# Two of eight channel chunks of a depthwise convolution are computed on GpSimd, each tap as a multiplication and an addition

## What was changed

The last two chunks of each layer (6 and 7) leave the VectorE loop. GpSimd does each of their taps 1 to 30 as a multiplication into a new buffer `ptmp` and an addition onto `cv`, 120 instructions a layer, each waiting for the one that it reads from. VectorE keeps 180 taps a layer instead of 240, with smaller numbers a step, and waits for GpSimd as well before the layer norm.

```diff
-GLU_TAPS = (0, 3, 6, 6, 6, 6, 6, 6)
+POOL_CHUNKS = 2
+GLU_TAPS = (0, 3, 4, 5, 5, 5, 5, 5)
 QK_TAPS = 2
-V_TAPS = (4, 4, 4, 4)
-SCORE_TAPS = 8
-G_TAPS = (5, 4)
-MG_TAPS = (5, 4, 5, 4, 4, 4, 4, 4, 4, 1, 1, 1, 1, 1, 1, 1)
+V_TAPS = (3, 3, 3, 3)
+SCORE_TAPS = 6
+G_TAPS = (3, 3)
+MG_TAPS = (3, 3, 3, 2, 2, 2, 2, 2, 2, 1, 1, 1, 1, 1, 1, 1)
...
+        ptmp = sb("ptmp", [P, POOL_CHUNKS, T])
...
+            def last_chunks(l):
+
+                for n in range(POOL_CHUNKS * (TAPS - 1)):
+                    t, c = n // POOL_CHUNKS + 1, KC - POOL_CHUNKS + n % POOL_CHUNKS
+                    done = l * POOL_CHUNKS * (TAPS - 1) + n
+                    if t == 1:
+                        pool.wait_ge(tap0, KC * l + c + 1)
+                    if done >= POOL_CHUNKS:
+                        pool.wait_ge(pool_conv, done - POOL_CHUNKS + 1)
+                    part = ptmp[:, n % POOL_CHUNKS, :]
+                    nc.gpsimd.tensor_scalar(part, up[:, c, t:t + T], tap(l, c, t), None, ALU.mult).then_inc(pool_tap, 1)
+                    pool.wait_ge(pool_tap, done + 1)
+                    nc.gpsimd.tensor_tensor(cv[:, c, :], cv[:, c, :], part, ALU.add).then_inc(pool_conv, 1)
+            last_chunks(0)
 
             pool.wait_ge(lact, KC)
             nc.gpsimd.memset(up[:, :, 0:PAD], 0.0).then_inc(pad_zero, 1)
+            last_chunks(1)
...
-                for n in range(first, min(last, KC * taps)):
+                for n in range(first, min(last, (KC - POOL_CHUNKS) * taps)):
...
-                        last = KC * (TAPS - 1) if j == LN_MEAN else done + RO_TAPS[j]
+                        last = (KC - POOL_CHUNKS) * (TAPS - 1) if j == LN_MEAN else done + RO_TAPS[j]
...
-                        dve.wait_ge(conv, (l + 1) * KC * (TAPS - 1))
+                        dve.wait_ge(conv, (l + 1) * (KC - POOL_CHUNKS) * (TAPS - 1))
+                        dve.wait_ge(pool_conv, (l + 1) * POOL_CHUNKS * (TAPS - 1))
                         halves(cv, lsum1)
```

More of the change, by code:

```diff
@@ L243, in build @@
         sig_done, u_done = sem("sig_done"), sem("u_done")
-        tap0, conv = sem("tap0"), sem("conv")
+        tap0, conv, pool_tap, pool_conv = sem("tap0"), sem("conv"), sem("pool_tap"), sem("pool_conv")
         rot_step, qk_done = sem("rot_step"), sem("qk_done")
@@ L621, in conv_ops @@
                     else:
-                        dve.wait_ge(conv, l * KC * taps + n - 1)
+                        dve.wait_ge(conv, l * (KC - POOL_CHUNKS) * taps + n - 1)
                     nc.vector.scalar_tensor_tensor(out=cv[:, c, :], in0=up[:, c, t:t + T], scalar=tap(l, c, t),
```

## The computation

```python
def mixer(x, ...):
    hn = rmsnorm(x, norm_g)
    proj = hn @ w_in                                  # q, k, v, gates, GLU value and gate
    q, k, v, g_ret_out, glu_val, glu_gate, gate_logits = jnp.split(proj, SPLITS, axis=-1)
    ...                                               # branch A: retention over q, k, v
    u = glu_val * jax.nn.sigmoid(glu_gate)            # branch B
    u = lax.conv_general_dilated(                     # causal, depthwise, 31 taps
        u, conv_w[:, None, :], window_strides=(1,), padding=[(CONV_KERNEL - 1, 0)],
        dimension_numbers=('NWC', 'WIO', 'NWC'), feature_group_count=CONV_WIDTH) + conv_b
    u = jax.nn.silu(layernorm(u, conv_ln_g, conv_ln_b))
    branch_conv = u @ w_conv_o + b_conv_o
    gates = jax.nn.sigmoid(gate_logits + b_gate)
    g_a, g_b = jnp.split(gates, N_BRANCHES, axis=-1)
    merged = g_a * branch_ret + g_b * branch_conv
    return merged @ w_out
```

## Baseline

| | before |
|---|---|
| time, median of 3 runs | 1392.3 us (1392.29 to 1392.39) |
| span of the profiled execution | 1388.9 us |
| TensorE matmul busy | 1358.8 us, 98% |
| VectorE busy | 1100.4 us, 79% |
| ScalarE busy | 743.3 us, 54% |
| GpSimd busy | 3.4 us, 10 instructions |
| TensorE in the chain that ended last | 96% |
| convolution taps on VectorE | 480 instructions, from 32.4 to 812.8 us |

### Its profile

One profiled execution on the slowest core, in us unless ns is written; L12 is line 12 of the kernel. 1 busy time (PEld: TensorE's weight loads), 2 busy tenths in 40 slices (PEclk: granted clock), 3 DMA queues, 4 the chain that ended last, 5 costly groups with the idle time before them and its releaser, 6 DMA issues.

```text
span 1388.9 us, 25265 instructions
## 1 busy us (share of the span) xinstructions
PE 1358.8 (98%) x9782; PEld 1313.8 (95%) x9782; DVE 1100.4 (79%) x1465; ACT 743.3 (54%) x801; POOL 3.4 (0%) x10
## 2 busy tenths in 40 slices
PE   8999999999999999999999999999999999999997
PEld 8998999999999999999899999999999999999996
DVE  5999989776655555598999977668888889889886
ACT  5534435564444444543444556436666666667664
POOL 0000000000000000000000000000000000000000
PEclk9999999999999999899999999989999999999998
DMA  6656545546465655366654555555988988988870
GB/s 252 193 180 190 166 138 152 179 151 188 128 204 181 181 182 183 121 194 185 185 164 137 153 175 160 166 228 214 347 308 326 347 316 312 343 311 334 332 272 30
DMA packets 57096, 295.53 MB, mean 213 GB/s; under 512 B 6336, under 2 KB 6464, under 8 KB 44608
## 3 DMA queue, kind: packets, MB, share of 16 engines
q1 hardware_dynamic: 57024, 294.51, 63.0%
HBM read 293.44 MB, written 1.05 MB: 212 GB/s over the span
## 4 chain that ended last, share of the span: by engine, by line
PE 96%; DVE 2%; ACT 1%; DMA 0%; issue 0%; SPq 0%; DVEq 0%; ACTq 0%
PE pa L1035 14%; PE pa L1039 14%; PE pa L1036 14%; PE pa L1342 9%; PE pa L1156 6%; PE pa L1321 6%; PE pa L1322 6%; PE pa L1325 6%; PE pb L1036 2%; PE pb L1035 2%; PE pb L1039 2%; PE pa L1053 2%; PE pb L1297 1%; PE pb L1296 1%; PE pb L1179 1%; PE pa L1061 1%
## 5 line engine op out<-in xcount | busy, mean ns | idle before, releaser
L371 ACT CAST whi<-raw 128x1024 fp32r<-128x1024 f32 x290 | 303.2, 1047 | 325.6 <-PE pa L1039 227.7
L611 DVE TENSOR_TENSOR wlo<-raw,whi 128x1024 fp32r<-128x1024 f32 x290 | 353.8, 1221 | 136.1 <-ACT whi L371 132.8
L854 DVE TENSOR_TENSOR blo<-braw,bhi 128x3072 fp32r<-128x3072 f32 (+1 forms) x98 | 302.6, 3094 | 44.2 <-ACT bhi L534 43.9
L1035 PE MATMUL pa<-hnh,whi 128*128 128x256 f32 x1280 | 315.6, 284 | 0.0
L1036 PE MATMUL pa<-hnl,whi 128*128 128x256 f32 x1280 | 314.0, 283 | 0.0
L534 ACT CAST bhi<-braw 128x3072 fp32r<-128x3072 f32 (+1 forms) x98 | 251.2, 2564 | 33.2 <-PE pa L1325 33.2
L1036 PEld LDWEIGHTS pa<-hnl,whi 128*128 128x128 f32 x1280 | 245.7, 192 | 0.0
L1035 PEld LDWEIGHTS pa<-hnh,whi 128*128 128x128 f32 x1280 | 245.6, 192 | 0.0
L623 DVE SCALAR_TENSOR_TENSOR cv<-up,con,cv 128x256 f32<-128x256 f32 x480 | 199.9, 478 | 8.7 <-ACT cv L414 8.7
L1039 PE MATMUL pa<-hnh,wlo 128*128 128x256 f32 x1280 | 179.7, 283 | 0.0
L1321 PE MATMUL pa<-bhi,xgh 128*128 128x384 f32 (+1 forms) x512 | 163.6, 329 | 2.2 <-DVE xgl L953 2.2
(11 more groups left out here) (224 smaller groups left out, 1990.6 us busy)
## 6 DMA issues: line engine op xcount, KB each, us to landing
raw<-wts SPq DMA_DIRECT2D x290, 512.0 KB, 3.7
braw<-big SPq DMA_DIRECT2D x72, 1536.0 KB, 7.8
braw<-last_group SPq DMA_DIRECT2D x24, 1024.0 KB, 5.5
con<-consts SPq DMA_DIRECT2D x1, 1752.0 KB, 11.7
x<-xt SPq DMA_DIRECT2D x4, 256.0 KB, 4.2
out<-yout SPq DMA_DIRECT2D x4, 256.0 KB, 2.2
con<-consts SPq DMA_DIRECT2D x1, 137.5 KB, 5.0
```

What stands on the lines that cost most here:

```text
L371: nc.scalar.copy(whi[:, u % RING, :], raw[:, u % RING, :]).then_inc(hi_done, 1)
L611: nc.vector.tensor_tensor(wlo[:, u % RING, :], raw[:, u % RING, :], whi[:, u % RING, :].bitcast(F32), ALU.subtract).then_inc(lo_done, 1)
L854: nc.vector.tensor_tensor(blo[:, j % BSPLIT, 0:w], braw[:, j % BRAW, 0:w], bhi[:, j % BSPLIT, 0:w].bitcast(F32), ALU.subtract).then_inc(lo ...
L1035: mm(dst(i), w, xh(i), start=first(i), stop=False, skip_group_check=True)
```

## Measured

New time over old: 1.0031, so close to no change.

The changed kernel takes 1396.5 us (1395.1 to 1397.0, 7 runs) against 1392.3 us (1391.4 to 1393.3, 7 runs) before: ratio 1.0031, 95% interval 1.0020 to 1.0041. It is slower by 4.2 us, which is 0.3%; the interval begins at the 0.2% within which two times count as the same. A loss of 50 us was forecast (1442 us, with a range of 1391 to 1480 us): the sign is as forecast, and the loss is a twelfth of it.

What follows compares the result with a forecast made beforehand. The prediction took TensorE to bound the mixers, so relieving VectorE alone would leave 1392 us. GpSimd's contention with VectorE would add 25 us of TensorE waits a layer: 1392 + 2 x 25 = 1442 us, range 1391 to 1480.

Steps and rivals of the forecast that it cites:

- TensorE bounds the mixers, and of its waits for VectorE only the one for the layer norm's sum is left, so relief of VectorE alone gives nothing: Mixers: TensorE busy in all 50 us of each stretch; taking 50 us of taps from VectorE alone leaves 1392 us.
- The wait for the layer norm's sum stays: Convolution's part: TensorE's wait of 2.9 us in both layers ends on the sum itself, behind the taps, so it remains.
- GpSimd and VectorE hold each other up while both read: VectorE's taps and low parts read two SBUF tensors; they and GpSimd's reads were expected to delay each other.
- VectorE loses most of 57 us a layer: GpSimd's estimated time, 0.35 us a multiplication and 0.6 us an addition, 57 us a layer, mostly lost to VectorE.
- That load falls into 100 us with 18 us of room: VectorE's room in those 100 us: about 6 us idle, 7 us of taps given back, some 5 us of lead.
- 25 us a layer: Loss reaching TensorE: about 57 - 18 = 39 us a layer, taken as 25 us because the hold is hardly complete.
- It reaches TensorE as waits for `wlo`: VectorE's loss beyond its room was to make TensorE wait for `wlo`, taken as 25 us a layer.
- The forecast form: The predicted shape of the loss: TensorE waiting for `wlo`, 25 us a layer.
- The prediction's other way: Engines hardly disturb each other, VectorE only gains slack, TensorE runs without a gap: 1391 to 1392 us; same 0.24.

## Review

### Why the prediction was right in its sign and wrong in its size and its path

**The main cause.** GpSimd's reads of SBUF hold up VectorE's instructions with two SBUF inputs, and VectorE then frees TensorE's PSUM banks too late in the G stage: TensorE waits 1.1 us there and falls behind by 1.34 us in each layer, 2.7 us of the 4.2 us. With GpSimd's taps left out that wait was gone and the remaining taps took 477 ns instead of 606. (That kernel's time, 1395.2 us, shows it less well, as 4.35 us of its traced lag arose behind the mixers at a granted clock of 0.84 against 0.91.) The rest, 2 x 0.84 = 1.7 us, is the new spread of VectorE's taps, which leaves two taps in the chain to the last low part ahead of the retention output. With those taps done earlier that gap fell from 1.7 to 0.8 us a layer and the kernel took 1393.7 us; with v-stage taps moved behind GpSimd's work as well it took 1391.7 us, level with the kernel before at 1391.6 us, GpSimd's work being whole in both.

**TensorE bounds the mixers, and of its waits for VectorE only the one for the layer norm's sum is left, so relief of VectorE alone gives nothing.** The conclusion is right, the reading of the waits is not. TensorE already stood for 0.8 us a layer at the start of the retention output, in a row that names no releaser (`PE pa L1035 <- issue: 1.6, 2, 0.8`): it went on at 273.50 us, 0.1 us behind the end of VectorE's last low part of the gated retention output. So one more place had no slack, and there the new order of the taps cost time. With no GpSimd work VectorE was busy for 43.5 us less than before and the kernel no faster; the only change on TensorE's path that came from the edit was a loss, the later end of the taps.

**The wait for the layer norm's sum stays.** Right: 2.9 us before and after. GpSimd ended near 230 us, ahead of the sum at 282 us.

**GpSimd and VectorE hold each other up while both read.** Right: with GpSimd's taps VectorE's took 606 ns, without them 477 ns. With 240 writes that read nothing in their place, 63 us a layer, they took 477 ns too. The Trainium skill (SBUF — State Buffer, Who interferes with whom) states that a VectorE instruction with two SBUF inputs contends with a GpSimd instruction that reads SBUF and not with one that only writes it; the runs agree on both halves (606 and 477 ns a tap).

**VectorE loses most of 57 us a layer.** This is the term that failed. It measured 58.0 us over both layers, 29.0 us a layer, half. The prediction took GpSimd's time in an instruction for VectorE's loss, and both sizes were off. GpSimd was busy for (211.6 + 107.9) / 2 = 160 us a layer, not 57. VectorE paid little of it: with the multiplications alone its busy time grew by 0.13 us for each, with the additions alone by 0.35 us. A multiplication spans 1.76 us in the mean and 0.92 us at the least, so it does most of the waiting itself.

**That load falls into 100 us with 18 us of room.** Also mis-sized. GpSimd needed 2.95 us for a tap in the v and G stages, for it waits for VectorE too, and its 60 taps lay over some 160 us. Take 60 to 210 us of layer 0, from the three stretches of 50 us: without GpSimd's taps VectorE is busy for 44.74 + 43.41 + 37.89 = 126.0 us and has 24.0 us free. With them it is busy for 48.44 + 50.00 + 50.00 = 148.4 us. The 22.4 us of extra load nearly fill the room. So instead of 25 us a layer only a remainder of 1.3 us reached TensorE.

**It reaches TensorE as waits for `wlo`.** Missed. The low parts stayed in time, and it was a rarer result of VectorE, the gated retention output, that came 3.9 us later against TensorE than before and kept it waiting for 1.1 us. The forecast form did appear when GpSimd did its additions alone and back to back: TensorE waited 13.6 us for low parts, and that kernel took 1415.0 us.

**A loss that was not foreseen.** The prediction did not compare where the tap tuples run out, before and after. Two taps ahead of the last low part of the gated retention output cost 1.7 of the 4.2 us. So the sign rests only in part on the mechanism that was forecast: had VectorE's lag stayed under its slack in the G stage, the kernel would still have been slower by this. The prediction's other way, an undisturbed TensorE and a time of 1391 to 1392 us, is what 1391.7 us shows once both places are given their slack back.

### What to carry to other kernels

Moving elementwise work to GpSimd from a VectorE that is off the path gave nothing here, and it isn't free for VectorE: a tap moved saved VectorE 0.42 us, and its two GpSimd instructions took 58.0 / 120 = 0.48 us from it. So this form of the move would not have unloaded VectorE even where VectorE is the bottleneck. Judge such a move by the added load against the room in the very stretch where it lies, and by the pace at which the GpSimd instructions come, and then look for the rarest result of VectorE that the bottleneck waits for. When work is taken out of an interleaved schedule, keep the point at which it ends, or what follows it moves.

### What the runs showed of the hardware

- Contention is lopsided. A GpSimd multiplication of 128x256 with one tensor input stretched to 2.15 us (0.92 us at the least) beside a low part that started 0.2 us behind it and kept its 1.21 us, and in the mean it cost VectorE 0.13 us; an addition with two tensor inputs spanned 0.74 us and made the tap beside it 0.96 instead of 0.48 us.
- Additions back to back were worse than additions with multiplications between them: 25.3 us lost in one run (1415.0 against 1389.7 us) and 4.2 us with twice the GpSimd instructions. The trace bears out 19.5 us of the single run: its waits for low parts are in no other trace, and its lag grows by 9.7 us there in each layer.
- VectorE's instructions with PSUM as one input (`rot`, 0.68 us for 128x512) were not stretched, not even beside additions back to back (0.67 us). Those with two SBUF inputs were: the taps from 478 to 606 ns, and beside additions back to back the low parts from 1.22 to 1.75 us.
